# GLA's gates in four row groups of the array, another order of MLA's units, and two silus elsewhere

**Profile.** The page is one execution under the profiler, slowest core; times in us unless marked ns, Lnnn a source line. Parts: engine busy times, 40 slices in busy tenths (PEclk is TensorE's granted clock), DMA queues, the critical chain, the costliest instruction groups (busy, mean ns, idle before and its releaser), DMA issues.

```text
span 2595.4 us, 31574 instructions
## 1 busy us (share of the span) xinstructions
PE 2437.3 (94%) x12759; PEld 1951.2 (75%) x12759; DVE 1249.9 (48%) x2558; ACT 1016.5 (39%) x1821; POOL 300.5 (12%) x368
## 2 busy tenths in 40 slices
PE   7998999999999999999999999799999889999777
PEld 6766778878778866687887887698787777688546
DVE  4454565444343454566443443423566653432585
ACT  3344233433232254333442331433555551542662
POOL 1012000100001012100100000000432240000230
PEclk9999999999999999999999999899999999799898
DMA  4212222333432321222424334021000000122001
GB/s 157 90 56 67 65 90 98 106 125 118 163 117 95 94 86 54 69 66 89 138 98 146 130 115 145 27 74 35 6 14 25 34 31 21 58 81 65 33 9 49
DMA packets 99809, 203.72 MB, mean 78 GB/s; under 512 B 7561, under 2 KB 14488, under 8 KB 99536
## 3 DMA queue, kind: packets, MB, share of 16 engines
q1 hardware_dynamic: 89568, 167.92, 19.4%
q0 software_dynamic: 10096, 33.78, 4.0%
HBM read 199.57 MB, written 2.11 MB: 78 GB/s over the span
## 4 chain that ended last, share of the span: by engine, by line
PE 80%; DVE 10%; ACT 7%; issue 2%; DMA 0%; POOL 0%; SPq 0%; DVEq 0%; ACTq 0%
PE ps L719 23%; PE ps L721 22%; PE ps L720 22%; DVE w_lo L692 2%; PE ps L2371 2%; PE ps L2388 2%; PE ps L889 1%; ACT w_hi L681 1%; PE ps L1246 1%; PE ps L1964 1%; PE ps L2548 1%; ACT gla_Qt L2906 1%; PE ps L1268 1%; PE ps L2255 1%; PE ps L1621 1%
## 5 line engine op out<-in xcount | busy, mean ns | idle before, releaser
L692 DVE TENSOR_TENSOR w_lo<-w_stage,w_hi 128x1024 fp32r<-128x1024 f32 (+5 forms) x328 | 370.7, 1172 | 484.0 <-ACT w_hi L681 481.9
L681 ACT ACTIVATE w_hi<-w_stage 128x1024 fp32r<-128x1024 f32 (+5 forms) x328 | 312.6, 1002 | 498.8 <-PE ps L721 498.8
L719 PE MATMUL ps<-hx_hi,w_hi 128*128 128x512 f32 (+2 forms) x1080 | 430.7, 399 | 6.0 <-DVE w_lo L692 3.3
L720 PE MATMUL ps<-hx_lo,w_hi 128*128 128x512 f32 (+2 forms) x1080 | 417.7, 387 | 0.0
L721 PE MATMUL ps<-hx_hi,w_lo 128*128 128x512 f32 (+2 forms) x1080 | 417.6, 387 | 0.0
L719 PEld LDWEIGHTS ps<-hx_hi,w_hi 128*128 128x128 f32 (+1 forms) x1080 | 202.7, 188 | 65.1 <-issue 20.0
L721 PEld LDWEIGHTS ps<-hx_hi,w_lo 128*128 128x128 f32 (+1 forms) x1080 | 202.5, 188 | 44.2 <-issue 0.8
L720 PEld LDWEIGHTS ps<-hx_lo,w_hi 128*128 128x128 f32 (+1 forms) x1080 | 202.9, 188 | 42.1 <-issue 2.5
L719 PE MATMUL ps<-w_hi,hx_hi 128*128 128x512 f32 (+1 forms) x512 | 206.1, 403 | 0.0
L719 PE MATMUL ps<-w_hi,hidden_hi 128*128 128x512 f32 x512 | 201.9, 394 | 0.0
L721 PE MATMUL ps<-w_hi,hidden_lo 128*128 128x512 f32 x512 | 199.4, 389 | 0.0
(11 more groups left out here) (453 smaller groups left out, 4189.9 us busy)
## 6 DMA issues: line engine op xcount, KB each, us to landing
w_stage<-in_w_ff SPq DMA_DIRECT2D x64, 1024.0 KB, 5.2
w_stage<-in_w_in SPq DMA_DIRECT2D x44, 1024.0 KB, 5.1
ada_stage<-in_ada_w POOLq DMA_DIRECT2D x24, 1024.0 KB, 5.6
w_stage<-in_gla_w_in SPq DMA_DIRECT2D x12, 1024.0 KB, 5.1
w_stage<-in_w_out SPq DMA_DIRECT2D x8, 1024.0 KB, 5.1
w_stage<-in_mla_w_in SPq DMA_DIRECT2D x6, 1024.0 KB, 5.3
w_stage<-in_w_proj_att SPq DMA_DIRECT2D x4, 1024.0 KB, 5.1
w_stage<-in_w_proj_mlstm SPq DMA_DIRECT2D x4, 1024.0 KB, 5.1
```

The costliest lines, as they stand in the source:

```text
L681: q.e.activation(hi[:, k, :], self.staged(i)[:, k, :], ACT.Copy).then_inc(*S.w_hi.of(part))
L692: q.e.tensor_tensor(lo[:, k, :], self.staged(i)[:, k, :], hi[:, k, :].bitcast(F32), ALU.subtract).then_inc(*S.w_lo.of(part))
L719: e.matmul(out, a[0], b[0], start=start, stop=False)
L720: e.matmul(out, a[0], b[1], start=False, stop=False)
```

**Starting point.**

| what | before |
|---|---|
| median of 3 runs (lowest, highest) | 2595.89 us (2587.83, 2597.49) |
| profiled execution: its time, its span | 2597.2 us, 2595.4 us |
| TensorE matmuls busy | 2437.3 us (94%) |
| VectorE busy | 1249.9 us (48%) |
| ScalarE busy | 1016.5 us (39%) |
| GpSimd busy | 300.5 us (12%) |
| mean granted TensorE clock | 0.972 |
| chain that ended last: TensorE, VectorE, ScalarE | 80%, 10%, 7% |

**Reference program.**

```python
# mLSTM's queries and keys: silu(causal_short_conv(...)); its output times sigmoid(mo)

def attention_blocks(q, k, v):          # MLA: 8 heads, softmax(q k^T) v
    ...
oc = attention_blocks(qc, kc, vc)       # context: 256 queries see 256 keys
ox = attention_blocks(qx, jnp.concatenate([kc, kx], axis=1), jnp.concatenate([vc, vx], axis=1))  # 512 queries see 768 keys

def gla_mixer(hc, hx, w_in, w_gf, b_gf, w_gb, b_gb, o_norm_g, w_out):
    ...
        q, k, v, gate, rf, rb = split_last(h @ w_in, sizes)     # rf, rb: rank 16 each
        gf = jax.nn.log_sigmoid((rf @ w_gf + b_gf).astype(F32)) / GLA_GATE_NORM
        gb = jax.nn.log_sigmoid((rb @ w_gb + b_gb).astype(F32)) / GLA_GATE_NORM
    ...
    # two scans over chunks of 128 tokens, forward and backward, 4 heads of 128
        o = rms_norm_2(o.astype(gate.dtype), o_norm_g).reshape(b, n, GLA_DV)
        return (o * jax.nn.silu(gate)) @ w_out
```

**Patch.** The rank weights are loaded four times side by side, so that the rank features stand in four groups of 32 partitions; each head's gate weights lie in its own group, and its matmul is placed at that group of array rows. The gates go through the 512 tokens of all heads, then the 256. The gate weights are cleared and loaded right behind the MLA output's row loads instead of behind the second norm. MLA's tiles go in the order 0, 4, 1, 5, 2, 3 (4 and 5 are the short context tiles) instead of 0 to 5. The silu of GLA's output gate goes behind the operands of the scan's first chunk of the last head. The silu of the mLSTM's queries and keys goes from within the attention to its end, and four steps of the projection (one unit) run ahead of the mLSTM.

```diff
@@ gla_tiles
-        self.rT = place("gla_rankT", [2 * GRANK, 768])
-        self.wg = place("gla_gate_w", [2 * GRANK, 2, GH * GDK])
+        self.wg = place("gla_gate_w", [P, 2, GDK])
+        assert self.at <= self.ctx_top
+        self.rT = place("gla_rankT", [P, 768])
@@ second_plan
-        plan += self.units("gla_r", w, 3072, 32)
+        plan += [(f"gla_r.{i}", src.unsqueeze(2).broadcast_to([P, k, GH, 2 * GRANK]), k, P)
+                 for i, (_, src, k, _) in enumerate(self.units("gla_r", w, 3072, 2 * GRANK))]
@@ sp_weights
-            q.e.dma_start(self.staged(i), src).then_inc(*self.S.w_load.of(i))
+            staged = self.staged(i)
+            if len(src.shape) == 4:
+                staged = staged.rearrange("p k (r n) -> p k r n", r=GH)
+                for k in range(src.shape[1]):
+                    q.e.dma_start(staged[:, k, :, :], src[:, k, :, :]).then_inc(*self.S.w_load.together(i))
+            else:
+                q.e.dma_start(staged, src).then_inc(*self.S.w_load.of(i))
@@ act_mlstm_inputs
-            if name == "mv":
-                self.act_mqk_silu(q, l)
@@ MLA's order
-    ALL = [(2 * p + c, t) for p in range(2) for t in range(T) for c in range(2)]
-    PAIRED = [(p, t) for p in range(2) for t in range(T)]
+    ALL = [(2 * p + c, t) for p in range(2) for t in (0, 4, 1, 5, 2, 3) for c in range(2)]
+    PAIRED = [(p, t) for p in range(2) for t in (0, 4, 1, 5, 2, 3)]
@@ pe_gla_gates
         for d in range(2):
+            for c, (at, n) in enumerate(self.SPANS):
+                for m in range(GH):
+                    b, rows = self.bank["lin", d, m, c], slice(2 * GRANK * m, 2 * GRANK * (m + 1))
+                    q.wait_ge(S.rank, c)
+                    q.wait_ge(S.gate_w_load, d)
+                    self.pe_bank(q, b)
+                    q.e.matmul(self.ps[:, b, 0:n], self.wg[rows, d, :], self.rT[rows, at:at + n], start=True, stop=True,
+                               tile_position=(2 * GRANK * m, 0)).then_inc(*S.gate_product.of((d, m, c)))
+                    self.full[b] = [(S.lin_dve if m % 2 else S.lin_act, (d, m, c))]
+
+    def pool_gate_weights(self, q):
+        S = self.S
+        q.e.memset(self.wg[:, :, :], 0.0).then_inc(*S.zeroed.of("gate_w"))
+        q.wait_ge(S.zeroed, "gate_w")
+        for d, name in enumerate(("gla_w_gf_2", "gla_w_gb_2")):
             for m in range(GH):
-                for c, (at, n) in enumerate(self.SPANS):
-                    b = self.bank["lin", d, m, c]
-                    q.wait_ge(S.rank, 1)
-                    q.wait_ge(S.gate_w_load, d)
-                    q.wait_ge(S.gate_w_load, 1)
-                    self.pe_bank(q, b)
-                    q.e.matmul(self.ps[:, b, 0:n], self.wg[:, d, m * P:(m + 1) * P], self.rT[:, at:at + n], start=True,
-                               stop=True).then_inc(*S.gate_product.of((d, m, c)))
-                    self.full[b] = [(S.lin_dve if m % 2 else S.lin_act, (d, m, c))]
+                at = 2 * GRANK * m + GRANK * d
+                q.e.dma_start(self.wg[at:at + GRANK, d, :], self.ins[name][0][:, m * GDK:(m + 1) * GDK]).then_inc(*S.gate_w_load.together(d))
@@ act_scan
             elif step == "keys":
                 self.kd_free(q, h, n)
                 self.act_decayed_keys(q, d, h, ch, self.kd_tile(h, n))
+                if (h, n) == (GH - 1, 0):
+                    self.act_gate_silu(q)
@@ pool_program
         self.pool_mla_output(q)
+        self.pool_gate_weights(q)
         self.pool_gla_start(q)
@@ act_program (pe_program and dve_program alike, without the silu)
-            run((self.act_mlstm(q, l), 1), (self.act_projection(q, l), 1))
+            projection = self.act_projection(q, l)
+            self.act_mqk_silu(q, l)
+
+            for _ in range(4):
+                next(projection)
+            run((self.act_mlstm(q, l), 1), (projection, 1))
...
-        self.act_gate_silu(q)
         self.act_scan(q)
```

More of the change, by code:

```diff
@@ L2525, in plan_gla_banks @@
         for d in range(2):
-            for m in range(GH):
-                for c in range(2):
+            for c in range(2):
+                for m in range(GH):
                     bank["lin", d, m, c] = turn.take()[0]
@@ L2538, in pe_gla_gates @@
         S, both = self.S, [(self.hx, SEQ), (self.hc, CTX)]
-        run((self.pe_features(q, "rank", self.halves("gla_r"), both, self.bank["rank"], lambda j: [(S.rank, j)], self.need_norm(q, ("mod", 1)), 1, 2 * GRANK), 1))
+        run((self.pe_features(q, "rank", self.halves("gla_r"), both, self.bank["rank"], lambda j: [(S.rank, j)], self.need_norm(q, ("mod", 1)), 1), 1))
         for d in range(2):
-            for m in range(GH):
-                for c, (at, n) in enumerate(self.SPANS):
-                    b = self.bank["lin", d, m, c]
-                    q.wait_ge(S.rank, 1)
-                    q.wait_ge(S.gate_w_load, d)
-                    q.wait_ge(S.gate_w_load, 1)
-                    self.pe_bank(q, b)
-                    q.e.matmul(self.ps[:, b, 0:n], self.wg[:, d, m * P:(m + 1) * P], self.rT[:, at:at + n], start=True,
-                               stop=True).then_inc(*S.gate_product.of((d, m, c)))
-                    self.full[b] = [(S.lin_dve if m % 2 else S.lin_act, (d, m, c))]
+            for c, (at, n) in enumerate(self.SPANS):
+                for m in range(GH):
+                    b, rows = self.bank["lin", d, m, c], slice(2 * GRANK * m, 2 * GRANK * (m + 1))
[10 more added lines that the diff above has]
+        for d, name in enumerate(("gla_w_gf_2", "gla_w_gb_2")):
+            for m in range(GH):
+                at = 2 * GRANK * m + GRANK * d
+                q.e.dma_start(self.wg[at:at + GRANK, d, :], self.ins[name][0][:, m * GDK:(m + 1) * GDK]).then_inc(*S.gate_w_load.together(d))
     def pool_gla_start(self, q):
@@ L2556, in pool_gla_start @@
         q.e.dma_start(self.gla_gate_row[:, :], self.gate_rows[1][0, :].partition_broadcast(P)).then_inc(*S.row_load.of("gla"))
-        q.e.memset(self.wg[:, :, :], 0.0).then_inc(*S.zeroed.of("gate_w"))
         q.e.memset(self.g_ones[:, :], 1.0)
@@ L2560, in pool_gla_start @@
             q.e.memset(self.cum[d][:, :, :, 0:1], 0.0).then_inc(*S.zeroed.of(("cum", d)))
-        q.wait_ge(S.zeroed, "gate_w")
-        q.e.dma_start(self.wg[0:GRANK, 0, :], self.ins["gla_w_gf_2"][0]).then_inc(*S.gate_w_load.of(0))
-        q.e.dma_start(self.wg[GRANK:2 * GRANK, 1, :], self.ins["gla_w_gb_2"][0]).then_inc(*S.gate_w_load.of(1))
     def act_gla_gates(self, q):
@@ L2571, in act_gla_gates @@
             q.wait_ge(S.norm_lo, (("mod", 1), KT - 1))
-            q.e.activation(self.rT[:, at:at + n], self.ps[0:2 * GRANK, self.bank["rank"][c], 0:n], ACT.Copy).then_inc(*S.rank.of(c))
+            q.e.activation(self.rT[:, at:at + n], self.ps[:, self.bank["rank"][c], 0:n], ACT.Copy).then_inc(*S.rank.of(c))
         for d in range(2):
-            for m in range(0, GH, 2):
-                for c, (at, n) in enumerate(self.SPANS):
+            for c, (at, n) in enumerate(self.SPANS):
+                for m in range(0, GH, 2):
                     bias = self.cols[:, GLA_B + 4 * d + m:GLA_B + 4 * d + m + 1]
@@ L2585, in dve_gla_gates @@
         for d in range(2):
-            for m in range(1, GH, 2):
-                for c, (at, n) in enumerate(self.SPANS):
+            for c, (at, n) in enumerate(self.SPANS):
+                for m in range(1, GH, 2):
                     bias = self.cols[:, GLA_B + 4 * d + m:GLA_B + 4 * d + m + 1]
@@ L3184, in pe_program @@
             run((self.pe_attention(q, l), 1), (self.pe_filler(q, l), 1))
-            run((self.pe_mlstm(q, l), 1), (self.pe_projection(q, l), 1))
+            projection = self.pe_projection(q, l)
+            for _ in range(4):
+                next(projection)
+            run((self.pe_mlstm(q, l), 1), (projection, 1))
             self.pe_mixing(q, l)
@@ L3245, in dve_program @@
             run((self.dve_attention(q, l), 1), (self.dve_filler(q, l), 1))
-            run((self.dve_mlstm(q, l), 1), (self.dve_projection(q, l), 1))
+            projection = self.dve_projection(q, l)
+            for _ in range(4):
+                next(projection)
+            run((self.dve_mlstm(q, l), 1), (projection, 1))
             self.dve_mixing(q, l)
```

**Estimate beforehand.** TensorE was taken to bound the kernel nearly everywhere, with ScalarE bounding the scan's start. Gates -16, scan -2, MLA -3 and mLSTM -2 us sum to -23 on 2595.89 us: 2573 us, range 2560 to 2586.

**Effect.** Change in run time: -1.1%.

| | before | changed |
|---|---|---|
| median (lowest, highest) | 2596.69 us, 4 runs (2587.83, 2600.14) | 2568.56 us, 4 runs (2563.17, 2569.72) |
| ratio to before | | 0.9893, 95% interval 0.9864 to 0.9921 |
| profiled execution: time, span | 2597.2, 2595.4 us | 2568.41, 2566.6 us |
| mean granted clock | 0.972 | 0.975 |
| TensorE busy | 2437.3 us | 2423.0 us |

The kernel became faster by 28.1 us (1.1%).

What follows compares the result with a forecast made beforehand.

Steps and rivals of the forecast that it cites:

- its four terms: Over the whole kernel: gates -16 us, scan -2 us, MLA -3 us, mLSTM -2 us.
- the terms that it named as soft: Scan, MLA and mLSTM: half of them on the range's one side, scan and mLSTM giving nothing or losing on the other.
- The gates: Gates' stage: four heads side by side cut 18.91 us to about 5.5, with earlier weights -16 us.
- weights loaded earlier: Ahead of the gates' first product: earlier gate weights give back the 2.6 us between copy and product.
- the evictions bound nothing: Gates' stage: evictions bound it no tighter than about 4.7 us, with ScalarE busy 6.42 us and VectorE 4.57 us before.
- The mLSTM: Attention and mLSTM: silu leaves attention and scores wait less, but the tail is uncovered; -2 us over two layers.
- an uncovered tail: mLSTM's end: the last four projection steps no longer cover the tail; with longer MLA tails it could cost some 6 us.
- MLA: MLA: short units between long ones save part of 8.3 us of waits, groups end on long units; -3 us.
- The scan: Scan's start: silu and table loads leave the path, up to -6.4 us, most given back; -2 us.
- Giving back: Inside the scan: silu and both loads return to ScalarE where it is busy 48.17 of 58 us, leaving -2 us.

**Why the prediction came out right in sum, and where its steps failed.**

The forecast was 2573 us, 23 us faster, in a range of 2560 to 2586; measured were 2568.56 us, 28.1 us faster. The main causes are two: the mLSTM's part, which alone made the kernel before 17.2 us faster, and the gates, whose stage fell from 18.91 to 4.15 us. The sum held, but only one of its four terms did. The other three missed, and by luck the misses nearly cancel. The range says little: it reached 13 us to each side, while the terms that it named as soft (scan, MLA, mLSTM) come to 7 us in all.

**The gates: right in size, with two misses inside that cancel.** Forecast was that four matmuls of 32 rows side by side shorten the gates from 18.91 us to some 5.5 us, and that weights loaded earlier give back another 2.6 us: 16 us. The stage took 4.15 us, and from the end of MLA's output to the first product of the keys 53.8 us became 35.7 us, 18.1 us less: 14.8 in the products themselves and the rest ahead of them, where the wait of 3.0 us for the gate weights is gone. (The earlier load was not run alone.) With all sixteen matmuls placed on one row group the stage took 16.63 us and the kernel 2579.68 us, 11.1 us more. The forecast had worked out 4.7 us, a quarter, at the clock of 0.55 of before; it was 1.00. Brought to that clock, the 18.91 us are some 10 us (an estimate, 18.91 times 0.55), so that running side by side gave a factor of some 2.5 and not four, and the clock gave the rest. The forecast had the evictions bound nothing. But the first eight products, into empty banks, took 1.57 us and the second eight 2.23 us behind a wait of 0.42 us for an eviction, while VectorE's eight evictions took 4.29 us, as long as the whole stage. The Trainium skill, page "TensorEngine Tiling (Array Packing)", section "Theoretical Speedup", puts the gain from tiling a dimension of at most 32 at up to 4 times; the runs show 16.63 to 4.15 us, 4.0 times, of which the fall of the clock in the longer one is a part. The same page, section "PSUM Bottleneck", says that after such a speedup the copy out of PSUM may become the bottleneck and that both ScalarE and VectorE should make it; here they shared it, 3.96 and 4.29 us, and TensorE waited 0.42 us.

**The mLSTM: a term mis-sized by a factor of more than eight, and the main cause of the measured gain beside the gates.** Forecast was 2 us for a silu taken out of the attention, less what an uncovered tail costs; to the projection unit ahead of the mLSTM it gave only that cost and no gain. With both moves, and nothing else, put into the kernel before, it took 2580.05 against 2597.2 us, 17.2 us less. The silu moved alone gave 11.0 us (2586.21), the unit ahead alone 6.9 us (2590.92 against 2597.8). The single traces divide it otherwise (5.8 and 10.5 us by the start of MLA, 18.4 together), so the shares of the two stay open. For the silu the mechanism was the one named. In the attention of before ScalarE loaded a table for 1.28 us, took the silu for 3.72 us and then made the next weights' high part; TensorE waited up to 3.9 us, and the clock stood at 0.57 in the 4 us after. Windows of the kernel before around the silu (busy us of TensorE first, clock third from the end):

```profile
207.00:211.00 4.00, 3.54 (x20) 2.67 (x16) 0.00 (x0) 4.00 (x3) 0.00 (x0) 1.00 0.00 0
211.00:215.00 4.00, 0.55 (x4) 0.42 (x4) 3.22 (x5) 1.76 (x3) 0.80 (x1) 1.00 0.00 0
215.00:219.00 4.00, 4.00 (x11) 2.12 (x11) 1.31 (x4) 3.16 (x5) 1.23 (x2) 0.57 0.84 266
219.00:223.00 4.00, 4.00 (x30) 3.04 (x29) 0.46 (x2) 0.52 (x3) 2.04 (x2) 1.00 0.00 0
```

In the 4 us at 0.57 TensorE finished 11 matmul records, and in the next 4 us 30 (not all of one shape; a full product of 512 columns took 0.80 us in the first and 0.39 at 1.00). The wait is thus paid twice, and in two layers: with the silu moved alone the attention of layer 0 took 5.9 us less, 2.8 of idle time and 3.1 of busy time. What was left out of the sum is the second payment. Some of the gain goes back at the mLSTM's start, where the scores then waited up to 6.8 us and the stage behind the attention took 3.2 and 2.8 us more; the unit ahead fills that. The table of waits had the attention's wait at 11.1 us in five for its low part, and I took the mLSTM's own wait of 11.3 us for the whole. The unit ahead shortened the wait for the first scores and also took the clock of that stage from 0.97 to 1.00: 7.3 us in the second layer, of which 3.0 were idle time and 4.3 busy time, in the trace of an execution 6 us shorter than the median of its kernel. The tail that it uncovered had been named in the forecast; it costs 3.0 us of waits in two layers, and 2.3 us more for the low parts of the weights (6.0 against 3.7 us). The Trainium skill, page "TensorE: Matmul & The Clock Gate", section "The HAM clock gate", says that "the default state is throttled, and activity releases the throttle"; this trace agrees, 0.57 behind 3.45 us of idle time in 4 us and 1.00 again after 4 us of work. Being busy was not enough everywhere: with all gate matmuls on one row group the clock fell to 0.50 while TensorE was never idle.

**MLA: the wrong sign.** Forecast was that short units between long ones cut the waits for copies, of 8.3 us, and give 3 us. The step failed: that wait fell to 5.5 us, but two others for the same tile grew, and all of them together stayed at 10.2 us. With the old order put back into the changed kernel it took 2563.53 us, 5.0 us less, and in its trace MLA took 314.4 us against 317.7, with TensorE as busy and 3.1 us less idle; the scores waited 2.1 us for ScalarE's probabilities, against 5.0. Each group now ends on long units: the tail behind its last scores was 13.1 us instead of 10.2 in the last group and 35.3 instead of 32.4 in the first, up to the next group's scores. The forecast named this cost and set it below the gain. The intervals of the two kernels overlap, so the size is uncertain, 3 us by the traces and 5 by the medians. The sign has the traces on its side (the new order 315.9 us and more in three, the old one 314.4 and less in five), though the clock alone moved the old order's time by 9.7 us.

**The scan: probably the wrong sign.** Forecast was that the silu of the output gate leaves the path ahead of the scan for up to 6.4 us and gives most back inside, 2 us in all. The scan did start 5.5 us sooner against the kernel with silu put back, but then lasted 9.6 us longer, and the kernel with silu put back took 2562.35 us, 6.2 us less, again with overlapping intervals; between the two traces 3.4 us of it lie from the gates to the end of the scan. The longer scan itself is shown (89.2 to 91.6 us in three traces with the silu inside, 82.0 to 82.2 in five without); the net loss is less sure. ScalarE's 6.45 us in one piece, behind the operands of the first chunk of the last head, held TensorE for 4.76 us, and the clock, low at the scan's start in either place, was low a second time: 0.50 from 2416 to 2420 us, where it was 1.00 with the silu put back. Giving back was forecast as the same microseconds on ScalarE; it was a new wait of TensorE plus the clock after it.

**The sum.** The parts measured by medians are -17.2 for the mLSTM, +5.0 for MLA and +6.2 for the scan; with -18.1 for the gates, from the traces, they come to -24.1 of the 28.1 us. The two profiled executions, 28.8 us apart, show where the rest is. Up to MLA's first scores the changed one took 18.4 us less, in MLA 7.2 more, in MLA's output 1.0 less, and from there to the first product of GLA's output 16.6 less. These 16.6 are 20.0 for the gates (18.1 of them by the first product of the keys; 334.9 us before, 314.9 with the changed gates and the scan's silu in its old place) less 3.4 for the silu's new place. Of MLA's 7.2 us, 3.3 are the order's, and the others go with the clock: the old order took 304.7 us where its mean clock was 1.00 and 314.4 where it was 0.94. Executions of the kernel before ranged from 2585.14 to 2600.46 us, so a term of a few microseconds is uncertain by either measure. A kernel with neither of the two losing moves was not run.

**What to carry to other kernels.**

A long piece of work on ScalarE that TensorE doesn't need (a silu over 4096 columns) is best put where TensorE has queued products that hang on nothing from ScalarE. Placed among operands that TensorE takes one by one, 6.45 us of it cost TensorE a wait of 4.76 us here and then a stretch at 1.2 GHz. So when a wait is sized, the clock behind it belongs to the sum: read the windows of the few microseconds after the wait. And a part that looks small by its name may hold the largest wait of its stage, so rank waits by stage before sizing the terms; a total that comes out right says nothing of its terms until each part has been run alone.

**What the runs showed of the hardware that was not expected.**

- A busy TensorE is no guard for the clock: with 32 rows at work and no idle time it fell from 1.00 to 0.57 and 0.50 within 8 us, and the next full products began at 0.53. The same matmuls four abreast kept 1.00.
- The clock alone moves the time of unchanged code: MLA in the old order took 304.7 us at a mean clock of 1.00 and 314.4 us at 0.94, so a gain of a few microseconds read off two traces may belong to a stage that nobody touched.
